# Merge-gate column blocks placed between the column groups of the input projection

## What was changed

The 16 blocks of the merge gates no longer stand behind QA. Three stand behind QB, three behind CMP, three behind WKV and seven behind QA. One list, `main`, holds the merged order of the 72 steps; all engines walk it, the four PSUM banks go round by a step's place in it, the weight ring takes its items in that order, and VectorE's bisection takes one bit at every second place of it from QB on. The transposes of QA's last three steps, which stood behind the first three gate steps, now each follow two steps behind their own step as elsewhere.

```diff
--- before.py
+++ after.py
@@ -252,9 +252,18 @@
     def chunk_items(src, first, width):
         return [[(src[:, 2 * n:2 * n + 2, first:first + width], 0, 2, width)] for n in range(KT // 2)]
 
-    items1 = sum((chunk_items(w_in, *COLS[c]) for c in ORDER), [])
-    NCH = len(items1)
-    items1 += [[(w_in[:, :, o_gm + P * j:o_gm + P * (j + 1)], 0, KT, P)] for j in range(2 * KT)]
+    GATES_AFTER = {IDX: 0, QB: 3, CMP: 3, WKV: 3, QA: 7}
+    items1, main, chunk_at, gate_at = [], [], {}, []
+    for ch, c in enumerate(ORDER):
+        chunk_at[ch] = len(items1)
+        items1 += chunk_items(w_in, *COLS[c])
+        main += [("z", NT * ch + i) for i in range(NT)]
+        for _ in range(GATES_AFTER[c]):
+            j = len(gate_at)
+            gate_at.append(len(items1))
+            items1.append([(w_in[:, :, o_gm + P * j:o_gm + P * (j + 1)], 0, KT, P)])
+            main += [("g", 2 * j), ("g", 2 * j + 1)]
+    pos_of = {step: n for n, step in enumerate(main)}
     wa = A["w_branch_nsa"][0].rearrange("(k p) c -> p k c", p=P)
     wb = A["w_branch_dsa"][0].rearrange("(k p) c -> p k c", p=P)
     wo = A["w_out"][0].rearrange("(k p) c -> p k c", p=P)
@@ -271,7 +280,11 @@
             items2 += [[(wd[:, 2 * a:2 * a + 2, 512 * n:512 * (n + 1)], 0, 2, 512)] for a in range(FT // 2)]
 
     Z_STEPS, G_STEPS = 8 * len(ORDER), 4 * KT
-    free1 = [8 * (n // 4) + 7 if n < NCH else Z_STEPS + 2 * (n - NCH) + 1 for n in range(len(items1))]
+    free1 = [0] * len(items1)
+    for ch, n in chunk_at.items():
+        free1[n:n + 4] = [pos_of["z", NT * ch + NT - 1]] * 4
+    for j, n in enumerate(gate_at):
+        free1[n] = pos_of["g", 2 * j + 1]
     M_STEPS, O_STEPS, F_STEPS = 2 * KT, 2 * NT, FT
     free2 = [2 * j + 1 for j in range(KT)] + [M_STEPS + 8 * (n // 4) + 7 for n in range(8)]
     for t in range(2):
@@ -454,12 +467,11 @@
     gD = scratch["gates"]
 
 
-    for n in range(len(items1)):
-        if n < NCH:
-            ch, a = n // 4, n % 4
-            w1.gone.append((w1.freed, 3 * ch + a + 1) if a < 3 else (z_ps, 8 * ch + 8))
-        else:
-            w1.gone.append((g_ps, 2 * (n - NCH) + 2))
+    w1.gone = [None] * len(items1)
+    for ch, n in chunk_at.items():
+        w1.gone[n:n + 4] = [(w1.freed, 3 * ch + a + 1) for a in range(3)] + [(z_ps, 8 * ch + 8)]
+    for j, n in enumerate(gate_at):
+        w1.gone[n] = (g_ps, 2 * j + 2)
     w2.gone = [(m_ps, 2 * j + 2) for j in range(KT)]
     frees = 0
     for n in range(2):
@@ -551,12 +563,6 @@
                 dst, src = kD["slc" if c == CMP else "win"][:, :, tok(i)], t[:, 0:4, :]
             sp.dma_start(dst, src.bitcast(F32)).then_inc(spilled[n % 2], 16)
 
-        for q in range(Z_STEPS + 3):
-            if q < Z_STEPS:
-                for n in w1.due(q, RAW + RING):
-                    w1.load(sp, n)
-            if q >= 3:
-                spill(q - 3)
         def load_q(k):
             set_, i = ("dsa", k) if k < NT else ("nsa", k - NT)
             if k >= 2:
@@ -571,15 +577,19 @@
             load_q(0)
             load_q(1)
 
-        for g in range(G_STEPS):
-            for n in w1.due(Z_STEPS + g, RAW + RING):
-                w1.load(sp, n)
-            if g == 4:
+        last_z = pos_of["z", Z_STEPS - 1]
+        for at_, (kind, n) in enumerate(main):
+            for item in w1.due(at_, RAW + RING):
+                w1.load(sp, item)
+            if kind == "g":
+                sp.wait_ge(g_out, n + 1)
+                sp.dma_start(gD[n // 2, :, HALF * (n % 2):HALF * (n % 2 + 1)], gst[n % 2][:])\
+                    .then_inc(g_stored[n % 2], 16)
+            if at_ >= 3 and main[at_ - 3][0] == "z":
+                spill(main[at_ - 3][1])
+            if at_ == last_z + 5:
                 sp.wait_ge(zt_ps, len(turned))
                 first_queries()
-            sp.wait_ge(g_out, g + 1)
-            sp.dma_start(gD[g // 2, :, HALF * (g % 2):HALF * (g % 2 + 1)], gst[g % 2][:])\
-                .then_inc(g_stored[g % 2], 16)
 
 
         sp.wait_ge(g_ps, G_STEPS)
@@ -708,13 +718,11 @@
 
         for n in range(RING):
             w1.split_lo(pool, n)
-        for q in range(Z_STEPS):
-            for n in w1.due(q, RING):
-                w1.split_lo(pool, n)
-            rope_cos(q)
-        for g in range(G_STEPS):
-            for n in w1.due(Z_STEPS + g, RING):
-                w1.split_lo(pool, n)
+        for at_, (kind, n) in enumerate(main):
+            for item in w1.due(at_, RING):
+                w1.split_lo(pool, item)
+            if kind == "z":
+                rope_cos(n)
 
         pool.wait_ge(g_ps, G_STEPS)
         pool.wait_ge(pos_in, 16 * 4)
@@ -824,7 +832,7 @@
 
         def z_evac(q):
             c, i = zsteps[q]
-            ps = psA[:, q % 4, :]
+            ps = psA[:, pos_of["z", q] % 4, :]
             act.wait_ge(z_ps, q + 1)
             if q >= 2:
                 act.wait_ge(rope_done, q - 1)
@@ -880,16 +888,23 @@
                     last = a_.copy(tq[s_ % 2][:, 4 * g:4 * g + 4, :], ps)
                 last.then_inc(zt_out, 1)
 
-        def stage2(first, stop):
-            for q in range(first, stop + 2):
-                if q < stop:
-                    for n in w1.due(q, RING):
-                        w1.split_hi(act, n)
-                    z_evac(q)
-                if first <= q - 1 < stop:
-                    block_hi(q - 1)
-                if first <= q - 2 < stop:
-                    turned_out(q - 2)
+        def gate_evac(g):
+
+            act.wait_ge(g_ps, g + 1)
+            if g >= 2:
+                act.wait_ge(g_stored[g % 2], 16 * (g // 2))
+            a_.activation(gst[g % 2][:], psA[:, pos_of["g", g] % 4, :], ACT.Sigmoid).then_inc(g_out, 1)
+
+        def stage2():
+            for at_ in range(NT, len(main)):
+                for n in w1.due(at_, RING):
+                    w1.split_hi(act, n)
+                kind, n = main[at_]
+                (z_evac if kind == "z" else gate_evac)(n)
+                if main[at_ - 1][0] == "z" and at_ > NT:
+                    block_hi(main[at_ - 1][1])
+                if main[at_ - 2][0] == "z" and at_ > NT + 1:
+                    turned_out(main[at_ - 2][1])
 
         def id_relu(v):
 
@@ -925,14 +940,7 @@
         for v in range(EARLY, len(iunits)):
             id_relu(v)
         act.wait_ge(id_ps, len(iunits))
-        stage2(NT, Z_STEPS)
-        for g in range(G_STEPS):
-            for n in w1.due(Z_STEPS + g, RING):
-                w1.split_hi(act, n)
-            act.wait_ge(g_ps, g + 1)
-            if g >= 2:
-                act.wait_ge(g_stored[g % 2], 16 * (g // 2))
-            a_.activation(gst[g % 2][:], psA[:, g % 4, :], ACT.Sigmoid).then_inc(g_out, 1)
+        stage2()
 
 
         for u in range(STEPS6):
@@ -1098,21 +1106,26 @@
                 turn4(turn_bank(("x", i, g)), [xs[i % 2][:, P * k:P * (k + 1)] for k in range(4 * g, 4 * g + 4)])\
                     .then_inc(xt_ps, 1)
 
+        def bank_out(at_):
+
+            kind, n = main[at_]
+            return (z_out if kind == "z" else g_out), n + 1
+
         def z_step(q):
             c, i = zsteps[q]
             width = COLS[c][1]
-            if q >= 4:
-                pe.wait_ge(z_out, q - 3)
+            if pos_of["z", q] >= 4:
+                pe.wait_ge(*bank_out(pos_of["z", q] - 4))
             if q == NT:
                 pe.wait_ge(sc_done, len(iunits))
             if q < NT:
                 pe.wait_ge(xl_done, 2 * (q + 1))
             for a in range(KT // 2):
-                n = 4 * (q // NT) + a
+                n = chunk_at[q // NT] + a
                 if i == 0:
                     pe.wait_ge(w1.lo_done, n + 1)
                 hi, lo = w1.parts(n, 2)
-                mm = three(psA[:, q % 4, 0:width],
+                mm = three(psA[:, pos_of["z", q] % 4, 0:width],
                            [((xTh[:, 2 * a + k, tok(i)], xTl[:, 2 * a + k, tok(i)]), (hi[:, k, :], lo[:, k, :]))
                             for k in range(2)], a == 0, a == KT // 2 - 1)
                 if i == NT - 1 and a < KT // 2 - 1:
@@ -1128,12 +1141,20 @@
                     src = [kcvc[q % 2][:, P * b:P * (b + 1)] for b in range(2)]
                 turn4(turn_bank(("z", q, g)), src).then_inc(zt_ps, 1)
 
-        def stage2(first, stop):
-            for q in range(first, stop + 2):
-                if q < stop:
-                    z_step(q)
-                if first <= q - 2 < stop - 3:
-                    z_turn(q - 2)
+        def gate_step(g):
+            n, half = gate_at[g // 2], slice(HALF * (g % 2), HALF * (g % 2 + 1))
+            pe.wait_ge(w1.lo_done, n + 1)
+            pe.wait_ge(*bank_out(pos_of["g", g] - 4))
+            hi, lo = w1.parts(n, KT)
+            three(psA[:, pos_of["g", g] % 4, :], [((hi[:, k, :], lo[:, k, :]), (xTh[:, k, half], xTl[:, k, half]))
+                                                  for k in range(KT)]).then_inc(g_ps, 1)
+
+        def stage2():
+            for at_ in range(NT, len(main)):
```

(30 more changed lines are left out.)

## What the kernel has to compute

```python
xn = rmsnorm(h)
z  = xn @ w_in        # 2332 columns of q, k, v, indexer; then 2048 columns of the two merge gates
y_A = NSA(z) @ w_branch_nsa
y_B = DSA(z) @ w_branch_dsa   # indexer scores, top-256 keys per query, attention over them
h  = h + (sigmoid(g_A) * y_A + sigmoid(g_B) * y_B) @ w_out
h  = h + swiglu(rmsnorm(h))
return rmsnorm(h)
```

## Where the time went without the edit

| | us |
|---|---|
| median of 3 runs | 1875.36 |
| lowest, highest | 1873.67, 1880.94 |
| span of the profiled execution | 1870.0 |
| TensorE matmul busy (PE) | 1777.7 (95%) |
| VectorE busy (DVE) | 837.2 (45%) |
| ScalarE busy (ACT) | 672.4 (36%) |
| GpSimd busy (POOL) | 584.2 (31%) |

### Its profile

How to read it: one execution, slowest core, us unless ns; L and a number is a source line. 1 busy time by engine, 2 the same in 40 slices (tenths; PEclk the granted TensorE clock), 3 DMA queues, 4 the chain that set the end, 5 groups by cost and what they waited for, 6 DMA issues and landing times.

```text
span 1870.0 us, 25106 instructions
## 1 busy us (share of the span) xinstructions
PE 1777.7 (95%) x9596; PEld 1526.2 (82%) x9596; DVE 837.2 (45%) x1796; ACT 672.4 (36%) x1310; POOL 584.2 (31%) x366
## 2 busy tenths in 40 slices
PE   6789979999999999999999989999999999999997
PEld 5667768888898999899988878888888888888886
DVE  6689788999135545566646322111131012311102
ACT  5543333221355467655522023322222223222222
POOL 3303233221220011321122024454454444544541
PEclk9899999999999989999999999999999999999999
DMA  5103232532422001001044223333333333433331
GB/s 175 45 12 103 80 96 86 174 90 74 113 64 113 24 29 30 12 17 31 1 130 141 80 85 96 91 100 103 90 102 102 101 90 90 140 105 93 101 102 68
DMA packets 179462, 158.01 MB, mean 84 GB/s; under 512 B 16912, under 2 KB 145936, under 8 KB 179088
## 3 DMA queue, kind: packets, MB, share of 16 engines
q1 hardware_dynamic: 179344, 156.41, 27.4%
HBM read 131.22 MB, written 25.17 MB: 84 GB/s over the span
## 4 chain that ended last, share of the span: by engine, by line
PE 84%; DVE 8%; ACT 3%; issue 2%; POOL 2%; DMA 1%; SPq 0%; DVEq 0%; ACTq 0%; POOLq 0%
PE psA L1075 18%; PE psA L1077 18%; PE psA L1076 18%; PE psT L1257 9%; PE psT L1082 7%; PE psA L1142 3%; PE psA L1141 3%; PE psT L1075 2%; PE psT L1077 2%; PE psT L1076 2%; POOL w_lo L319 1%; DVE rotated L1474 1%; DVE equal L1534 1%; DVE above L1534 1%; PE psT L1266 1%
## 5 line engine op out<-in xcount | busy, mean ns | idle before, releaser
L319 POOL TENSOR_TENSOR w_lo<-w_raw,w_hi 128x1024 fp32r<-128x1024 f32 (+2 forms) x184 | 453.6, 2479 | 657.4 <-ACT w_hi L314 657.4
L314 ACT CAST w_hi<-w_raw 128x1024 fp32r<-128x1024 f32 (+2 forms) x184 | 186.6, 1038 | 660.4 <-PE psA L1077 525.9
L1075 PE MATMUL psA<-hTh,w_hi 128*128 128x512 f32 x704 | 273.9, 389 | 0.2 <-POOL w_lo L319 0.2
L1076 PE MATMUL psA<-hTl,w_hi 128*128 128x512 f32 x704 | 273.9, 389 | 0.0
L1077 PE MATMUL psA<-hTh,w_lo 128*128 128x512 f32 x704 | 273.9, 389 | 0.0
L1820 DVE TENSOR_TENSOR act<-silu,psA 128x512 f32<-128x512 f32 x44 | 30.2, 687 | 393.5 <-ACT silu L1046 393.5
L971 ACT ACTIVATE p<-s,nmax 128x640 f32<-128x640 f32 (+7 forms) x192 | 144.0, 750 | 120.3 <-DVE nmax L1647 119.1
L1075 PEld LDWEIGHTS psA<-hTh,w_hi 128*128 128x128 f32 x704 | 132.1, 188 | 28.2 <-issue 0.6
L1076 PEld LDWEIGHTS psA<-hTl,w_hi 128*128 128x128 f32 x704 | 132.1, 188 | 27.4
L1077 PEld LDWEIGHTS psA<-hTh,w_lo 128*128 128x128 f32 x704 | 132.1, 188 | 27.2
L1082 PE MATMUL psT<-ident,p 128*128 128x128 f32 x816 | 131.0, 281 | 18.8 <-DVE yTl_dsa L1706 4.7
(11 more groups left out here) (259 smaller groups left out, 3544.4 us busy)
## 6 DMA issues: line engine op xcount, KB each, us to landing
w_raw<-in_w_gate_dram SPq DMA_DIRECT2D x44, 512.0 KB, 3.8
w_raw<-in_w_up_dram SPq DMA_DIRECT2D x44, 512.0 KB, 3.9
w_raw<-in_w_down_dram SPq DMA_DIRECT2D x44, 512.0 KB, 3.8
w_raw<-in_w_in_dram SPq DMA_DIRECT2D x28, 512.0 KB, 3.9
scratch_gates<-gate_out SPq DMA_DIRECT2D x32, 256.0 KB, 2.9
gates<-scratch_gates SPq DMA_DIRECT2D x32, 256.0 KB, 4.1
xr<-in_x_dram SPq DMA_DIRECT2D x8, 512.0 KB, 4.9
scratch_q_dsa<-turned SPq DMA_DIRECT2D x8, 512.0 KB, 2.6
```

Source lines behind the costliest of these rows:

```text
L314: nc.scalar.copy(self.hi[n % RING][:, 0:u], self.raw[n % RAW][:, 0:u]).then_inc(self.hi_done, 1)
L319: nc.gpsimd.tensor_tensor(self.lo[n % RING][:, 0:u], self.raw[n % RAW][:, 0:u], self.hi[n % RING][:, 0:u].bitcast(F32), ALU.subtract).then ...
L1075: pe.matmul(ps, ah, bh, start=first, stop=False)
L1076: pe.matmul(ps, ah, bl, start=False, stop=False)
```

## Timing with the edit

The kernel now needs 0.73% more time.

| | before | after |
|---|---|---|
| median | 1877.4 us (5 runs) | 1890.6 us (5 runs) |
| lowest, highest | 1873.67, 1880.94 | 1885.07, 1898.71 |
| ratio, 95% interval | | 1.0073 [1.0048, 1.0098] |

The changed kernel is slower by 0.73%, some 13 us. The profiled execution of after has a span of 1896.8 us and is the slowest of its five; of it, what lies ahead of the attention is read here.

The account below looks back on a forecast made before the run. The prediction took TensorE to bound this stretch. A lag of 14 us less 5 us saved gave 9 us, with perhaps 1 us for the clock: 1885 us, 8 times in 10 between 1872 and 1896 us.

Parts of the forecast that it names:

- waits for weights go with the interleaving: At column group boundaries: merge-gate blocks need only one split block to start, so waits of about 12 us with the clock go.
- a wait of the transposes takes their place: Behind the first gate step: the transpose comes due some microseconds before its blocks exist, replacing most of the wait for weights.
- 5 us saved over the boundaries: Over three group boundaries: net saving of 5 us, since the transposes' wait replaces most of the one for weights.
- QA's end gets an extra wait: At QA's end: an extra wait, given no size of its own, absorbed by TensorE's idle time at the attention's start.
- The lag of 14 us at the attention's start: Before the attention's first row maximum: VectorE's lead of 28 us becomes a lag of about 14 us, with TensorE idle.
- The 55 us: VectorE's tail before the attention: loses nine bits of the bisection at 6.13 us each, 55 us.
- this contention: VectorE's tail: if contention had lengthened it before and boundary waits go in full, lag 5 us, 1868 us; faster: chance 0.08.
- the 97 us of 18 gate steps: TensorE's tail behind the last projection step: 14 gate steps instead of 32, 18 fewer, taking 97 us from it.
- The sum: Whole kernel: 14 us of lag less 5 us saved is 9 us slower, with perhaps 1 us for the clock.
- 1 for the clock: After the idle gap at the attention's start: perhaps 1 us for TensorE's slower clock.

## Afterwards

### Why the time came out near the forecast, and which of its terms were wrong

The main cause: TensorE, which takes its instructions in order, now comes to transposes whose input isn't there yet. Behind the first gate step after each of the four groups TensorE waits 6.5, 4.1, 5.1 and 6.6 us for rotated blocks of VectorE, 22.3 us in all, with its clock down to 0.66 to 0.84 around them, and this is more than the 9.1 us of weight waits that the change took away. With these transposes alone put one step later, at the same interleaving, the kernel took 1867.6 us where the changed one took 1890.6 and the one before 1877.4. The blocks are late because, in a group's last step, ScalarE's copy and GpSimd's product with the cosines stand behind four weight splits, and at QB and QA also because a bit of VectorE's bisection ends as late; with both out of the way, and the transposes left where the change put them, the kernel took 1862.2 us.

- **That waits for weights go with the interleaving was right.** TensorE waited 10.0 us for split weights before and 0.9 us after. The Trainium skill (Perfetto Trace Analysis, Optimization Strategy) says that interleaving stages with different limits can improve performance. The runs bear it out only once the in-order work fits: ratio 0.9950 with the later transposes, and 1.0073 as the change was made.
- **That a wait of the transposes takes their place was right in its mechanism and wrong in size.** The prediction had the waits for blocks replace most of the waits for weights and counted 5 us saved over the boundaries behind QB, CMP and WKV. In the timeline before, these boundaries cost 4.1, 3.0 and 5.2 us of waits, 12.3 us in sum (weights and transposes); after, 6.5, 4.1 and 0.9 + 5.1 us, 16.6 us. So it was 4 us lost, not 5 saved, with the slower clock still to be added. The prediction left the lateness at "some microseconds" and took 5 us from no row. Rows were there: the transposes of QB's last step but one began 12.8 us after its last product before, and 13.0 us after the change (166.20 to 179.20). In that time TensorE has one step of 5.4 us to do, be it a gate step or a projection step that is itself held up by weights. Waits moved from the weights to the blocks without getting shorter. Before, a slow stretch of the clock fell into this interval (from 172.67 to 176.4 us); after, it came behind the wait, where it delays gate steps: the first matmuls started 0.42 us apart, later ones 0.23.
- **That QA's end gets an extra wait was right.** It went from 1.0 to 6.6 us, as QA's last transposes now come one step earlier. With all gates put back behind QA, so that these are the only ones moved, the kernel took 1885.9 us, 8 us over the kernel before (1877.7 us in the same series). That is more than half of the 13 us, and the prediction had put it at nothing, as absorbed by the lag of the next point.
- **The lag of 14 us at the attention's start was the term that failed.** The prediction let VectorE's lead of 27.9 us turn into a lag of about 14 us, which would absorb QA's wait. After the change VectorE still led by 3.9 us. It had lost 67 us of its tail (before from 329.91, its first bit behind QA, to 467.83; after from 436.77 to 507.88), not 55. The 55 us were nine bits at 6.13 us, the length of an undisturbed bit. Before, twelve of GpSimd's splits of gate weights ran beside these bits and the selection, and an instruction of 0.17 us took up to 2.40 us; after, three did. The prediction named this contention, but only as a way in which it might be wrong. TensorE's tail, taken from VectorE's first bit behind QA to its first row maximum, shrank by 91 us and not by the 97 us of 18 gate steps; QA's wait and the slow clock fall into it. The lag itself is real: with the transposes one step later, and QA's wait down to 1.49 us, VectorE's selection ended about 6 us after TensorE's first scores, and TensorE waited 6.48 us for the first exponentials instead of 1.15.
- **The sum** of 14 less 5 and 1 for the clock, 10 us, stands beside 13 us measured. In the profiled executions the gates ended 16.1 us later: 1.4 us were there ahead of the first gate step, 11.6 us are longer waits, and the rest of about 3 us goes with the lower clock, which was not measured by itself and had been put at 1 us. The forecast came close by luck: the saving of 5 us and the lag of 14 us both failed to appear, and in their place came QA's longer wait (5.5 us), boundaries that lost 4 us, and more of the slow clock.

Why the blocks come late is settled for each group. Moving only the four bits of the bisection that run at a group's last step but one left all four waits (21.5 us in sum). Putting only ScalarE's copy and GpSimd's product with the cosines ahead of two of the four weight splits took away those behind CMP and WKV, 1879.6 us. Both together took away all four, 1862.2 us. At QB and QA two chains end at nearly the same time, and neither edit alone removes the wait there. Of the 23 us between the changed kernel and the one with later transposes, TensorE's waits between 120 and 540 us of the traces make up 14.5 (33.1 less 18.6); how much of the others the clock gave wasn't separated.

### What to carry to other kernels

When a step is put into a pipeline of in-order engines, every fixed distance in steps ("two steps later") has to be reckoned again in microseconds at the seam: how long after its producer does the block exist, and how much work has the consumer until then. A wait that a change removes can hide another that ends at about the same time; look for the second one before counting the gain. For a background job such as the bisection, take the length that it has where it runs, with what runs beside it, and not that of its undisturbed instance.

### What the runs showed of the hardware

Small instructions of VectorE were held up for as long as a GpSimd split ran. At QB's end of the changed kernel the two that make a bit's trial value took 2.37 and 2.30 us, beside two splits of 4.97 us together, where they take 0.17 us alone. The counts of the same bit, which also write out an accumulated sum, weren't held up: that of 128x896 took 1.14 us beside a split (171.00 to 175.78) and 1.14 us in the next bit, with none.

```profile
171.47 1.14 DVE L1543 TENSOR_SCALAR_CACHE_REDUCE above<-score,bit_try 128x896 f32<-128x896 f32 x1
...
183.25 1.14 DVE L1543 TENSOR_SCALAR_CACHE_REDUCE above<-score,bit_try 128x896 f32<-128x896 f32 x1
```

The Trainium skill (SBUF — State Buffer, Who interferes with whom) has VectorE and GpSimd share a port pair that one instruction holds to its end, and has it that `tensor_scalar` can need it, but not in the form that writes out its accumulator; the trace agrees on both.

TensorE's clock fell around waits of 4.1 to 6.6 us in an otherwise busy stretch (PEclk 0.66 to 0.88 in windows of 10 us); with the transposes one step later, where the longest wait at QB's end was 1.21 us, it stayed at 1.00. Short waits didn't keep it up everywhere. With all gates behind QA, waits of 1.04, 0.66 and 1.02 us at CMP's end were followed by a PEclk of 0.72 in 230:240; the kernel before, with 1.08, 0.51 and 1.40 us there, stayed at 1.00 in the same window. The Trainium skill (TensorE: Matmul & The Clock Gate, Part 1) has two levels of that clock, 1.2 and 2.4 GHz; starts 0.42 and 0.23 us apart, for the same matmul of 512 columns, are near this ratio.
